# A decoder step on one core: order of the last residual updates, of the transposes back and of the last sum of squares

**Profiler page.** The page is one execution under the profiler, slowest core; times in us unless marked ns, Lnnn a source line. Parts: engine busy times, 40 slices in busy tenths (PEclk is TensorE's granted clock), DMA queues, the critical chain, the costliest instruction groups (busy, mean ns, idle before and its releaser), DMA issues.

```text
span 2243.7 us, 45368 instructions
## 1 busy us (share of the span) xinstructions
PE 2198.4 (98%) x19729; PEld 2146.7 (96%) x19729; DVE 917.2 (41%) x1366; ACT 793.5 (35%) x1482; POOL 947.0 (42%) x786
## 2 busy tenths in 40 slices
PE   7999999999999999999999999999999999999998
PEld 7999999999889899999999999999998889999998
DVE  6423301666346833321163332037654675333113
ACT  4333322534244533332253333235143535333322
POOL 3644444433324444444444444444332344444442
PEclk9999999999999999999999999999999999999999
DMA  4333323322233233223223323233223133333231
GB/s 121 93 87 90 101 85 89 82 68 63 63 85 101 84 92 90 86 82 93 81 85 89 90 86 102 85 89 78 67 58 98 52 114 89 86 89 90 80 93 67
DMA packets 386181, 191.95 MB, mean 86 GB/s; under 512 B 31344, under 2 KB 384896, under 8 KB 385984
## 3 DMA queue, kind: packets, MB, share of 16 engines
q1 hardware_dynamic: 385984, 189.06, 30.3%
HBM read 180.26 MB, written 8.75 MB: 84 GB/s over the span
## 4 chain that ended last, share of the span: by engine, by line
PE 94%; DVE 4%; ACT 1%; issue 0%; DMA 0%; SPq 0%; POOL 0%; ACTq 0%
PE ps L779 86%; PE ps L1007 2%; DVE xn_lo L1799 1%; DVE x L1813 1%; DVE numer L2189 1%; PE ps L1257 0%; ACT xn_hi L1339 0%; PE ps L1112 0%; PE ps L1154 0%; PE ps L1142 0%; DVE acc L1792 0%; DVE y_ffn L1809 0%; DVE c_st L2162 0%; PE ps L805 0%; PE ps L1064 0%
## 5 line engine op out<-in xcount | busy, mean ns | idle before, releaser
L696 POOL TENSOR_TENSOR w_lo<-w_raw,w_hi 128x512 fp32r<-128x512 f32 (+1 forms) x680 | 885.9, 1307 | 1257.9 <-ACT w_hi L1328 1256.3
L779 PE MATMUL ps<-xn_hi,w_hi 128*128 128x272 f32 x3904 | 858.8, 293 | 24.9 <-DVE xn_lo L1799 18.1
L779 PE MATMUL ps<-xn_hi,w_lo 128*128 128x272 f32 x3904 | 843.4, 290 | 0.0
L779 PE MATMUL ps<-xn_lo,w_hi 128*128 128x272 f32 x3904 | 840.7, 289 | 0.0
L1328 ACT ACTIVATE w_hi<-w_raw 128x512 fp32r<-128x512 f32 (+1 forms) x680 | 415.6, 614 | 1059.5 <-PE ps L779 1002.7
L779 PEld LDWEIGHTS ps<-xn_hi,w_hi 128*128 128x128 f32 x3904 | 628.6, 189 | 49.0 <-DVE xn_lo L1799 22.6
L779 PEld LDWEIGHTS ps<-xn_lo,w_hi 128*128 128x128 f32 x3904 | 629.9, 190 | 0.3
L779 PEld LDWEIGHTS ps<-xn_hi,w_lo 128*128 128x128 f32 x3904 | 626.5, 190 | 0.0
L779 PE MATMUL ps<-h_hi,w_hi 128*128 128x272 f32 x1344 | 291.9, 288 | 0.0
L779 PE MATMUL ps<-h_lo,w_hi 128*128 128x272 f32 x1344 | 291.2, 288 | 0.0
L779 PE MATMUL ps<-h_hi,w_lo 128*128 128x272 f32 x1344 | 291.2, 288 | 0.0
(11 more groups left out here) (318 smaller groups left out, 1334.8 us busy)
## 6 DMA issues: line engine op xcount, KB each, us to landing
w_raw<-in_ffn_w_gate SPq DMA_DIRECT2D x168, 256.0 KB, 2.8
w_raw<-in_ffn_w_up SPq DMA_DIRECT2D x168, 256.0 KB, 2.8
w_raw<-in_ffn_w_down SPq DMA_DIRECT2D x160, 256.0 KB, 2.8
w_raw<-in_w_in SPq DMA_DIRECT2D x120, 256.0 KB, 2.9
w_raw<-in_w_out SPq DMA_DIRECT2D x32, 256.0 KB, 2.8
s_c<-in_state_mlstm_C SPq DMA_DIRECT2D x8, 512.0 KB, 6.2
out_c_s<-s_c SPq DMA_DIRECT2D x8, 512.0 KB, 5.3
tok_in<-in_x_prompt SPq DMA_DIRECT2D x4, 512.0 KB, 4.1
```

The source lines that it names most:

```text
L696: pool.tensor_tensor(w_lo[:, n % RING, 0:m], w_raw[:, n % RAW, 0:m], w_hi[:, n % RING, 0:m].bitcast(F32), ALU.subtract).then_inc(w_split, 1)
L779: mm = pe.matmul(pair(p)[:, a, :], w[:, q, ws], z[:, k, half(a)], start=(k == 0 and w is w_hi and z is hi), stop=(k == chunks - 1 and w is ...
```

**Starting point.**

| | before |
|---|---|
| median of 3 runs | 2241.55 us (2239.76 to 2242.52) |
| the profiled execution's own time | 2245.45 us |
| its span | 2243.7 us |
| mean granted clock of TensorE | 0.992 |
| busy: TensorE, VectorE, ScalarE, GpSimd | 98%, 41%, 35%, 42% |
| chain that ended last: TensorE, VectorE, ScalarE | 94%, 4%, 1% |

**Computes.**

```python
def rmsnorm(x, g):
    xf = x.astype(jnp.float32)
    y = xf * lax.rsqrt(jnp.mean(xf * xf, axis=-1, keepdims=True) + EPS)
    return (y * g.astype(jnp.float32)).astype(x.dtype)

def decoder_layer(x, ...):
    x = x + 0.5 * rmsnorm(swiglu(rmsnorm(x, g[0]), ...), g[1])
    ...
    x = x + rmsnorm(mix, g[3])
    x = x + 0.5 * rmsnorm(swiglu(rmsnorm(x, g[4]), ...), g[5])
    return x, new_state
```

**Patch.** The first half's updates run without `last_half`. After them VectorE makes only the product kept of tile 7's second half, and no sum: TensorE adds the last squares itself, by a second matmul with the ones on `gs`, accumulated on the first. Blocks 0 and 1 are transposed once the first half's x is updated. For blocks 2 to 4 TensorE goes chunk by chunk behind the updates of the second half, with a count on `out_turned` after chunk 3 and after chunk 7 of each block. Blocks 3 and 4 reuse the banks of blocks 0 and 1. ScalarE copies the first four chunks of blocks 2, 3 and 4 and the last four of block 2; VectorE copies the last four of blocks 3 and 4.

```diff
--- before.py
+++ after.py
@@ -290,6 +290,8 @@
         def before(table, u):
 
             return sum(table[s % 3] for s in range(u))
+
+        OUT_BANK = (0, 4, 2, 0, 4)
 
         def turn_index(v, a, k):
 
@@ -599,10 +601,12 @@
         def sync_end(sp):
 
             for j in range(NCH + 1):
-                if j != NCH:
+                if j < 2:
                     sp.wait_ge(out_kept_act, j + 1)
-                if j >= 2:
-                    sp.wait_ge(out_kept_dve, j - 1)
+                elif j == 2:
+                    sp.wait_ge(out_kept_act, NCH + 2)
+                else:
+                    sp.wait_ge(out_kept_dve, j - 2)
                 if j < NCH:
                     sp.dma_start(O["y_prompt"][0, j * P:j * P + P, :], tok_out[:, j, :]).then_inc(out_stored, 16)
                 else:
@@ -1304,20 +1308,33 @@
                         pe.transpose(ps[0:NS + HC, 7, 0:P], n_all[:], ident[:]).then_inc(n_out_turned, 1)
             wait(n_out_kept, 1)
 
+        def pe_back(pe, j, c):
+
+            w = P if j < NCH else NS
+            b = OUT_BANK[j] + c // 4
+            return pe.transpose(ps[0:w, b, (c % 4) * P:(c % 4) * P + P], x[:, c, j * P:j * P + w], ident[:])
+
         def pe_end(pe):
 
             u = SUBS - 1
-            pe_post_sum(pe, u, 1)
+            pe.matmul(ps[:, 7, 0:HT], ones[:], acc[:, half(1)], start=True, stop=False)
+            pe.wait_ge(y_squared, before(KEPT, SUBS))
+            pe.matmul(ps[:, 7, 0:HT], ones[:], gs[:, (DC - 1) % 3, half(1)], start=False, stop=True).then_inc(ssq_done, 1)
+            pe.wait_ge(y_kept, before(KEPT, SUBS) - 2)
+            pe.wait_ge(x_updated, turn_index(u, 0, DC - 1) + 1)
+            for j in range(2):
+                for c in range(DC):
+                    mm = pe_back(pe, j, c)
+                mm.then_inc(out_turned, 1)
             pe.wait_ge(y_kept, before(KEPT, SUBS))
-            for j in range(NCH + 1):
-                w = P if j < NCH else NS
-                b = (0, 4, 0, 4, 2)[j]
-                pe.wait_ge(x_updated, turn_index(SUBS - 1, 0 if j < 2 else 1, DC - 1) + 1)
-                if j in (2, 3):
-                    pe.wait_ge(out_kept_act, j - 1)
-                for c in range(DC):
-                    mm = pe.transpose(ps[0:w, b + c // 4, (c % 4) * P:(c % 4) * P + P], x[:, c, j * P:j * P + w], ident[:])
-                mm.then_inc(out_turned, 1)
+            for c in range(DC):
+                pe.wait_ge(x_updated, turn_index(u, 1, c) + 1)
+                for j in range(2, NCH + 1):
+                    if c == 0 and j > 2:
+                        pe.wait_ge(out_kept_act, j - 2)
+                    mm = pe_back(pe, j, c)
+                    if c % 4 == 3:
+                        mm.then_inc(out_turned, 1)
 
         def act_high(act, n):
 
@@ -1765,14 +1782,16 @@
 
         def act_end(act):
 
-            for j in range(NCH):
+            for j in range(2):
                 act.wait_ge(out_turned, j + 1)
-                b = (0, 4, 0, 4)[j]
-                if j < 2:
-                    act.activation(tok_out[:, j, :].rearrange("p (a n) -> p a n", a=2), ps[:, b:b + 2, :], ACT.Copy
-                                   ).then_inc(out_kept_act, 1)
-                else:
-                    act.activation(tok_out[:, j, 0:512], ps[:, b, :], ACT.Copy).then_inc(out_kept_act, 1)
+                act.activation(tok_out[:, j, :].rearrange("p (a n) -> p a n", a=2), ps[:, OUT_BANK[j]:OUT_BANK[j] + 2, :], ACT.Copy
+                               ).then_inc(out_kept_act, 1)
+            for j in range(2, NCH + 1):
+                w = P if j < NCH else NS
+                act.wait_ge(out_turned, j + 1)
+                act.activation(tok_out[0:w, j, 0:512], ps[0:w, OUT_BANK[j], :], ACT.Copy).then_inc(out_kept_act, 1)
+            act.wait_ge(out_turned, NCH + 2)
+            act.activation(tok_out[:, 2, 512:1024], ps[:, OUT_BANK[2] + 1, :], ACT.Copy).then_inc(out_kept_act, 1)
 
         def dve_keep(dve, u, y, t, a=None):
 
@@ -1934,10 +1953,16 @@
             def last_half(k):
                 if k == 4:
                     dve_keep(dve, v, y_ffn, DC - 1, 1)
-            dve_turn_half(dve, v + 1, y_ffn, 0, last_half)
+            if v < SUBS - 1:
+                dve_turn_half(dve, v + 1, y_ffn, 0, last_half)
+                dve_turn_half(dve, v + 1, y_ffn, 1)
+                dve_x_sum(dve, v + 1)
+                return
+            dve_turn_half(dve, v + 1, y_ffn, 0)
+            dve.wait_ge(y_squared, before(KEPT, SUBS))
+            dve.tensor_scalar(y_ffn[:, DC - 1, half(1)], pair((DC - 1) % 3)[:, 1, :], gain(l, 5, DC - 1), None, ALU.mult
+                              ).then_inc(y_kept, 1)
             dve_turn_half(dve, v + 1, y_ffn, 1)
-            if v < SUBS - 1:
-                dve_x_sum(dve, v + 1)
 
         def dve_mix(dve, l):
 
@@ -2360,14 +2385,10 @@
 
         def dve_end(dve):
 
-            for j in range(2, NCH + 1):
-                dve.wait_ge(out_turned, j + 1)
+            for j in (NCH - 1, NCH):
                 w = P if j < NCH else NS
-                b = (0, 4, 0, 4, 2)[j]
-                if j < NCH:
-                    dve.tensor_copy(tok_out[:, j, 512:1024], ps[:, b + 1, :]).then_inc(out_kept_dve, 1)
-                else:
-                    dve.tensor_copy(tok_out[0:NS, j, :].rearrange("p (a n) -> p a n", a=2), ps[0:NS, b:b + 2, :]).then_inc(out_kept_dve, 1)
+                dve.wait_ge(out_turned, NCH + j)
+                dve.tensor_copy(tok_out[0:w, j, 512:1024], ps[0:w, OUT_BANK[j] + 1, :]).then_inc(out_kept_dve, 1)
 
         with nc.Block() as block:
```

**Outcome.** The edit hardly moved the run time (-0.14%).

| | before | after |
|---|---|---|
| median, 20 runs of each | 2242.97 us | 2240.11 us |
| ratio, 95% interval | | 0.9986 (0.9980 to 0.9992) |
| profiled execution, its own time | 2245.45 us | 2237.40 us |
| its span | 2243.7 us | 2235.0 us |
| mean granted clock of TensorE in it | 0.992 | 0.996 |

The kernel is 0.14% faster, 2.9 us by the medians (1.8 to 4.5 us by the interval). One of the 20 executions of the changed kernel took 9556.98 us at a granted clock of 0.212; it is in the median, but not in the ratio. The profiled executions differ by 8.7 us in their spans. So the two traces can't be subtracted as they stand, and the first question is which part of the 8.7 us is the change's.

The account below looks back on a forecast made before the run. Only the last 24 us counted, set by VectorE's updates, then TensorE's transposes. Last transpose at 2234.0 instead of 2240.13, then 5.0 us of stores instead of 3.6, gave 2239.0 for 2243.7, 4.7 us less: 2236.9 us, range 2235.3 to 2238.6.

Parts of the forecast that it names:

- The updates: VectorE's 16 updates of 0.35 us, run through without idling for the second half's square, end at 2233.2, a 1.5 us gain.
- TensorE's sum: Without VectorE's sum, the two matmuls with ones get their last operand earlier; second half's factor near 2227.5 instead of 2227.97.
- The transposes behind the chunks: At the end, about 22 transposes left after block 1's copy near 2229.6; last one ends at 2234.0, against 2240.13.
- The stores: After the last transpose, blocks 2, 3 and 4 ready within 1 us; the end comes 5.0 us later, where it was 3.6.
- Behind the last update stood 24 transposes of 0.224 us, 5.39 us in all: Kernel before, after VectorE's last update: 24 TensorE transposes took 5.39 us; in the changed kernel they follow the chunks.
- weighed half against full clock for the changed kernel: Last 22 transposes end near 2234.3 at half clock, 2233.6 at full; half clock from the first on leaves 2.6 us gain.
- The base: Starting time from which the forecast gain of 4.7 us was subtracted, giving 2236.9 us: 2241.55 us, a median of three runs.

**Why the prediction missed.**

The prediction was 2236.9 us, 4.7 us less than the kernel before; measured were 2240.11 us, 2.9 us less. The main cause of the measured outcome: the change shortens what follows the last matrix product, and by how much depends on TensorE's clock in the kernel before. Where the trace of before caught the last transposes at half clock, that part took 18.4 us; in another execution of the same kernel, with the last transposes at full clock, it took 16.2 us. The changed kernel took 13.8 us in both of its own. So the gain is 4.6 us in the one case and 2.4 us in the other, and the measured 2.9 us (1.8 to 4.5) lies between. A second comparison of the two kernels, with a ratio of 0.9979 (0.9971 to 0.9988), gave more, 5.35 us by the medians (2.7 to 6.5 by the interval); neither value alone lies in both intervals, a mixture does. A third kernel, the one before with spare matmuls in TensorE's idle stretches, splits these 5.35 us. Its clock was at 1.00 in its trace, and its median was 2.9 us below the kernel before and 2.4 us above the changed one. By this the first is what the clock took, and the second what the change is worth without it, as the 2.4 us between the traces have it. The 2.9 us have an interval of 0.4 to 4.3 us; the 2.4 us were not measured in a comparison of their own.

- **The updates.** The prediction said that, run through, they end 1.5 us earlier. They ended 9.4 us behind the last product before and 7.9 us after: 1.5 us. Right. With the updates run through and TensorE's sum, but without the new transposes, the kernel took 16.6 us behind the product instead of 18.4, with the last transposes mostly at half clock in both; 0.35 us of that are those transposes (5.04 us instead of 5.39).
- **TensorE's sum.** It was to bring the second half's factor, which VectorE's updates wait for, forward by 0.47 us. With VectorE's sum put back alone the factor stood 0.46 us later, and the kernel's end 0.4 us later. Right.
- **The transposes behind the chunks.** The last one was expected 8.7 us behind the product, as a middle between half and full clock; it came at 8.4 us, with the clock at 1.00. (22 transposes of 0.224 us from 2229.6 us on end at 2234.5 us, where the prediction has 2234.3; and 5.6 us from 2227.5 us give 2233.1, where it has 2233.2. Neither changes the picture.)
- **The stores.** They were to take back 1.4 us, with 5.0 us from the last transpose to the end instead of 3.6. They took 5.4 us, so the term was 0.4 us too small. Three blocks come ready within a microsecond, and the DMA engines then move 344 to 418 GB/s for 3 us.
- **What these make together** was 4.7 us against the one trace of before, where the two traces show 4.6 us. That it fits to 0.1 us is partly luck, since transposes 0.3 us earlier and stores 0.4 us longer cancel. The step that failed is another: "Behind the last update stood 24 transposes of 0.224 us, 5.39 us in all", taken as what every execution pays. In the same kernel executed again these 24 took 2.85 us. With spare matmuls in TensorE's idle stretches, which held the clock at 1.00, they took 2.85 us too, the time behind the product was 16.1 us, and the median was 2241.78 us against 2244.7 us (ratio 0.9989, 0.9981 to 0.9998). The prediction weighed half against full clock for the changed kernel, but not for the kernel before. It was the kernel before whose TensorE stood idle (0.96 and 2.2 us ahead of the first transposes) and whose clock fell in both of its executions.
- **The base.** The prediction subtracted from 2241.55 us, the median of three runs; twenty runs gave 2242.97 us. Of the 3.2 us between the predicted 2236.9 us and the measured 2240.11 us, 1.4 us are this and 1.8 us the gain. The 1.4 us are measured. How much of the 1.8 us is the step above, and how much is scatter, stays open, since the second comparison has 4.7 us within its interval and the first ends at 4.5. Three sets of the same kernel had medians of 2242.97, 2244.7 and 2243.94 us, all above the 2241.55. Single runs of before lay between 2239.76 and 2246.32 us, so a range of 3.3 us, laid around a median of three, was too narrow by its base alone.

That the end of one execution does not stand for the next agrees with a rule of the Trainium skill, TensorE: Matmul & The Clock Gate, section "What's actually happening". It tells of a kernel's start that the number of matmuls at the low clock is "run-variable" in one and the same kernel, and advises against fitting a model to one such count. The two executions of the kernel before, with 5.39 and 2.85 us for the same 24 transposes, show the same at a kernel's end.

How the parts share the gain is only partly shown. With the new transposes alone the time behind the product was 16.0 us (ratio 0.9991, 0.9982 to 1.0000). Blocks 0 and 1 were then still transposed late and partly at half clock, block 4 waited for ScalarE's copy of block 1, and 21 transposes ran in a row after it. With the updates and TensorE's sum alone it was 16.6 us at half clock. At full clock neither was seen: the estimates are 15.2 us for the transposes alone and 14.4 to 14.7 us for the updates with TensorE's sum, against 16.2 us without and 13.8 us with both. By these the larger share of the 2.4 us is the updates'.

In how many executions of the kernel before the last transposes run at half clock stays open: two were seen, one of each kind. The medians only bound it.

**What to carry to other kernels.**

Before a term is taken from a low-clock row, ask whether the row would be the same in the next execution: price a stretch near idle time of TensorE at either clock, and give the gain as two numbers. For a change of 0.1 to 0.2%, compare the changed stretch from a fixed landmark (here the end of the last large product), since the whole spans of one kernel differ by more than the gain (here by 5.9 us), and add up the clock withheld ahead of it: of the 3.7 us by which two executions of the kernel before differ there, 3.4 us are the clock's. And at a kernel's end, blocks that become ready together queue for the DMA engines: of 3.9 us saved ahead of the stores at full clock (the last transpose 12.3 us behind the product before, 8.4 after), 1.5 us went back to them.

**What the runs showed of the hardware.**

- Spare matmuls in TensorE's idle stretches made the kernel before faster in the median by 2.9 us (ratio 0.9989, 0.9981 to 0.9998), and in its trace the clock was 1.00 in every stretch up to the last transpose.
- Up to the end of the last product the same instructions on TensorE took from 2221.2 to 2225.3 us in the eight profiled executions. In them the clock withheld 8.5 to 13.7 us (one less the granted clock, times the length, read every 2 us); once that is taken off, 2210.5 to 2212.7 us are left.
- In the second execution of the kernel before the clock fell once the transposes had begun, and it was back at 1.00 right behind 16 of them, with nothing else run on TensorE in between. Its busy time by stretch:

```profile
2225.00:2225.50 0.50, 0.00 (x0) 0.02 (x1) 0.50 (x3) 0.00 (x0) 0.00 (x0) 1.00 0.00 0
2225.50:2226.00 0.50, 0.48 (x4) 0.50 (x5) 0.50 (x3) 0.00 (x0) 0.00 (x0) 0.80 0.00 0
2226.00:2228.90 2.90, 2.90 (x14) 2.51 (x12) 2.90 (x10) 1.02 (x1) 0.00 (x0) 0.50 0.00 0
2228.90:2229.40 0.50, 0.01 (x1) 0.00 (x0) 0.50 (x2) 0.45 (x1) 0.00 (x0) 0.69 0.45 180
2229.40:2231.00 1.60, 0.00 (x0) 0.00 (x0) 1.57 (x5) 0.57 (x1) 0.00 (x0) 1.00 0.78 315
```

  In the changed kernel it stayed at 1.00 through all 40 transposes. In the first execution of the kernel before it stayed at 0.50 from 2229.8 to 2240.0 us, though nearly all of the 40 transposes ran in that time, with a gap of 2.4 us between the first 16 and the last 24. The Trainium skill, TensorE: Matmul & The Clock Gate, section "Part 4: PE-mode transpose", says that the full clock does not engage for the transpose mode. The first execution of the kernel before would fit that, but the rows above and the changed kernel show it otherwise for fp32 transposes, and they decide.
- A transpose in fp32 took 0.119 us in a row at full clock (24 in 2.85 us, 16 of them of 128x128 and 8 of the 32 samples) and 0.224 us with most of them at half clock (24 in 5.39 us).
